# Second block of a two-block model: the conv branch's panels and the conv gate's panels run in small units inside the attention's steps

## The chip, the cores and the metric

One core of a Trainium2 chip runs the whole program in one launch. The metric is device microseconds of one execution. Engines are called TensorE (PE in the views, with PEld for its weight loads), VectorE (DVE), ScalarE (ACT), GpSimd (POOL) and SyncE (SP, which issues DMAs).

## The reference, cut to what matters

Two transformer-like blocks run one after the other on a sequence of 1024 tokens of 1024 features, in float32. The change touches the mixing part of the second block only:

```
h      = modulate(rms_norm(x), shift, scale)
proj   = h @ w_in                       # columns: bg cg u (512 each), q k v (512 each), ga gb (1024 each)
y_conv = (bg * conv3(cg * u)) @ w_proj_conv          # causal depthwise conv, 3 taps, 512 channels
A[t,s] = sigmoid(z_ts) * prod_{s<j<t} (1 - sigmoid(z_tj)),  z = q.k/8,  s < t only   # 8 heads of 64
y_attn = (A @ v) @ w_proj_attn
merged = sigmoid(ga) * y_conv + sigmoid(gb) * y_attn
x      = x + gate * rms_norm(merged @ w_out)
```

The first block lies ahead of this and both feed-forward parts (one ahead, one behind) are untouched.

## The kernel before

**Products.** Every large product is split in two: each operand is a high part in the fast float32 format (hi) and the rest (lo), and a product is three matmuls, hi by hi, hi by lo and lo by hi. `act_hi` and `act_lo` hold the normalised input with features on partitions, 8 slices of 128 features by 1024 tokens. A *panel* is 128 output features: two halves of 512 tokens, 8 slices each, three matmuls per slice, so 48 matmuls of 512 columns (24 for the two projections `w_proj_conv` and `w_proj_attn`, which contract 512 features).

**Weights.** SyncE loads a panel's weights (512 KB) to a raw buffer, GpSimd splits it into a hi and a lo slab (`Ring.split`, L390 and L393), and TensorE uses the slab. The class `Ring` holds the order: a load waits until the raw buffer has been split, a split until the slab's former panel is done. Rings R5 to R9 serve the part in question, with 2 to 4 slabs.

**Order of the mixing part.** (1) Conv: 4 steps of 3 panels (cg, u, bg; `conv_step`). VectorE multiplies u by cg, makes three tap passes over 1024 columns (L3219, L3221) and multiplies by bg; ScalarE and VectorE split the result in hi and lo. (2) Conv merge (`merge_gate`, `merge_projection`): 8 panels of ga, on which ScalarE makes the gate, and 8 half-size panels of `w_proj_conv`; VectorE multiplies them into `merged`. (3) v in token order (L1195 to L1197), and q and k of the first pair of heads (L1754 to L1756). (4) Attention. (5) Attention merge: the same as (2) with gb and `w_proj_attn`, added to `merged`. (6) Output projection.

**Attention.** There are 4 pairs of heads, and 16 *items* for each pair: 8 query tiles of 128 tokens, in the order 3, 4, 2, 5, 1, 6, 0, 7, by two heads. Query tile t has (t+1) x 128 columns of scores. An item runs through the engines: scores on TensorE (L1770, plain float32, 64 rows); for both heads of a tile the mask of its last 128 columns on VectorE (L3247); two sigmoids on ScalarE, of z and of -z (L2430, L2433); a product scan from the right and a multiplication on VectorE (L3254, L3255); the transposition of the weights on TensorE (L1785), block by block of 128, in groups of up to four blocks; the copy of each group to SBUF on ScalarE (L2441); and the product with v on TensorE (L1798), for a tile's two heads together. TensorE's order is written out by hand: step s issues the next scores, the transpositions of item s-2 (`SB_LAG_TURN`) and the v product of item s-4 (`SB_LAG_PV`). Transpositions alternate between two PSUM banks (4 and 5). In pairs 0 to 2 the steps also hold slices of the next pair's q and k panels (`sb_project`, two slices in most steps, 96 matmuls in a pair); in pair 3 there is nothing to put in.

All engines work in order; an instruction that waits holds up all behind it on its engine.

Of the kernel before, what the change touches and what calls it, by code (L numbers as in the profile page):

```python
# [7 lines left out]
F32 = mybir.dt.float32  # L8
# [38 lines left out]
CONV2_ORDER = (1, 2, 0)  # L47
# [56 lines left out]
def up_adds(n):  # L104
# [23 lines left out]
    "x_added": ("wu_done", 16), "hid_stored0": ("w_kv_in", 16), "hid_stored1": ("gdn_vec_in", 48),  # L128
}
# [21 lines left out]
def down_before(i):  # L151
# [6 lines left out]
SB_SLOTS = 4  # L158
SB_LAG_TURN, SB_LAG_PV = 2, 4
# [4 lines left out]
SB_SHARE = ((0, 1), (2, 3), (4, 5), (6, 7), (0, 1), (2, 3), (4, 5), (6, 7),  # L164
            (0, 1), (2, 3), (4, 5), (6, 7), (0, 1, 2), (3, 4, 5), (6, 7), ())
# [260 lines left out]
def two_blocks(nc, d, out):  # L426

    ctx = ExitStack()
    with ctx:
# [162 lines left out]
        cg_t = sb("c_gate", 193, [P, SEQ])  # L592
        conv2_y = sb("conv2_y", 197, [P, SEQ])
        vpad = sb("conv2_in", 203, [P, SEQ + CONV2_TAPS - 1])
        y_hi = sb("conv2_out_hi", 57, [P, CONV2_PANELS, SEQ], F32R)
        y_lo = sb("conv2_out_lo", 73, [P, CONV2_PANELS, SEQ], F32R)
        merged = sb("merged_feat", 153, [P, KD, SEQ])
        conv_gate = [sb(f"conv_gate{i}", 185 + 4 * i, [P, SEQ]) for i in range(2)]
        v2 = sb("v2_tok", 185, [P, NT, SB_HEADS, SB_DIM])
        q2 = [sb(f"q2_feat{i}", kb, [P, SEQ]) for i, kb in enumerate((17, 81))]  # L600
        k2 = [sb(f"k2_feat{i}", kb, [P, SEQ]) for i, kb in enumerate((21, 85))]
        sb_rest = [sb(f"sb_rest{i}", kb, [P, SEQ]) for i, kb in enumerate((41, 77))]
        sb_w = [sb(f"sb_weights{i}", kb, [P, w]) for i, (kb, w) in enumerate(((73, HALF), (75, HALF), (49, SEQ), (53, SEQ)))]
        sb_at = [sb(f"sb_weights_t{i}", kb, [P, HALF]) for i, kb in enumerate((201, 203, 205, 45))]
        o2 = sb("o2_feat", 57, [P, CONV2_PANELS, SEQ])
        o2_hi = sb("o2_feat_hi", 73, [P, CONV2_PANELS, SEQ], F32R)
        o2_lo = sb("o2_feat_lo", 185, [P, CONV2_PANELS, SEQ], F32R)
        attn_gate = [sb(f"attn_gate{i}", 57 + 4 * i, [P, SEQ]) for i in range(2)]
        attn_part = [sb(f"attn_part{i}", 65 + 4 * i, [P, SEQ]) for i in range(2)]
# [7 lines left out]
        R5 = Ring(sem, 3 * CONV2_PANELS, raws[:3], slab_hi[:3], slab_lo[:3], R3)  # L617
        R6 = Ring(sem, 2 * KD, raws, slab_hi, slab_lo, R5)
        R7 = Ring(sem, 4, raws, slab_hi, slab_lo, R6)
        R8 = Ring(sem, SB_HEADS, raws[:2], slab_hi[:2], slab_lo[:2], R7)  # L620
        R9 = Ring(sem, 2 * KD, raws, slab_hi, slab_lo, R8)
# [3 lines left out]
        MERGE_GATES = ((6, 0), (0, 2))  # L625
        MERGE_PROJS = ((2, 4), (4, 6))

# [16 lines left out]
        x1_spill = nc.dram_tensor("x1_spill", [NT, P, D], F32, kind="Internal").ap()  # L647
        w_in2 = d["w_in_2"][0].rearrange("(k p) n -> p k n", p=P)
# [90 lines left out]
        def _(sp):  # L739
# [176 lines left out]
            def w2_panel(col, j):  # L916

                return w_in2[:, :, bass.ds(col + j * P, P)]

            def conv_loads(i, slabs=range(3)):  # L920
                for j in slabs:
                    R5.load(sp, 3 * i, j, panel_view, w2_panel(CONV2_ORDER[j] * CONV2, i))

            conv_loads(0, range(2))
            sp.wait_ge(sem("ada_used"), N_MOD * KD + 2)
            conv_loads(0, range(2, 3))
            with sp.Fori(0, CONV2_PANELS - 1) as i:
                conv_loads(i + 1)

            def merge_loads(ring, gate_col, proj, i, slabs=range(4)):  # L930

                for j in slabs:
                    if j < 2:
                        ring.load(sp, 4 * i, j, panel_view, w2_panel(gate_col, 2 * i + j))
                    else:
                        ring.load(sp, 4 * i, j, lambda raw: raw[:, 0:HALF].rearrange("p (k n) -> p k n", n=P),
                                  proj[:, :, bass.ds((2 * i + j - 2) * P, P)])

            sp.wait_ge(sem("resid_done"), 2 * NT)
            merge_loads(R6, IN2_GA, w_pc, 0)  # L940
            with sp.Fori(0, KD // 2 - 1) as i:
                merge_loads(R6, IN2_GA, w_pc, i + 1)
            for j in range(4):
                R7.load(sp, 0, j, half_view(HALF), w_in2[:, 2 * j:2 * j + 2, IN2_V:IN2_V + HALF])
            with sp.Fori(0, SB_HEADS // 2) as i:
                R8.load(sp, 2 * i, 0, panel_view, w2_panel(IN2_Q, i))
                R8.load(sp, 2 * i, 1, panel_view, w2_panel(IN2_K, i))
            merge_loads(R9, IN2_GB, w_pa, 0, range(2))
            sp.wait_ge(sem("sb_o_done"), SB_HEADS + 2)
            merge_loads(R9, IN2_GB, w_pa, 0, range(2, 4))  # L950
            with sp.Fori(0, KD // 2 - 1) as i:
                merge_loads(R9, IN2_GB, w_pa, i + 1)
# [13 lines left out]
        def _(pool):  # L966
# [7 lines left out]
            for name, credit in (("kk_prod", 1), ("o_taken", 1), ("o_ss_done", 1), ("ada_used", 2), ("ada_read", 1), ("c2_cg_read", 1), ("c2_v_done", 1), ("c2_y_done", 1),  # L974
                                 ("m_gate_read", 2), ("m_done", 2), ("sb_o_done", 2)):
                pool.sem_inc(sem(name), credit)
# [127 lines left out]
            with pool.Fori(0, CONV2_PANELS - 1) as i:  # L1104
                for j in range(3):
                    R5.split(pool, 3 * i + 3, i + 1, j)

            def merge_splits(ring, i, slabs=range(4)):
                for j in slabs:
                    ring.split(pool, 4 * i, i, j, 1024 if j < 2 else HALF)  # L1110
# [2229 lines left out]
```

## Time and profile before

| | |
|---|---|
| three runs | 2832.59, 2834.52 and 2838.2 us |
| median | 2834.52 us |
| span of the profiled execution | 2830.2 us |
| TensorE busy | 2686.8 us, 95% of the span |
| VectorE, ScalarE, GpSimd busy | 61%, 40%, 19% |
| mean granted TensorE clock | 0.986 of full |
| chain that ended last | TensorE 80%, VectorE 10%, ScalarE 4%, GpSimd 3% |

The profiled execution is told by its span, from the first to the last instruction; no other time of its own stands on the page. A busy TensorE is not one at its peak: matmuls overlap, and a matmul of 512 columns is recorded with 0.39 us while the next starts after 0.23 us. So the cost of a matmul is read from start to start.

### The profile page before, as it was taken

To read this page: it belongs to the slowest core of one execution; us is meant where nothing else is said; L and a number is where in the kernel's file an instruction comes from. 1 tells how busy PE (TensorE), PEld (TensorE's weight loads), DVE (VectorE), ACT (ScalarE), POOL (GpSimd) and SP (SyncE) were. 2 spreads that over 40 slices of the span, in tenths; PEclk is the share of its full clock that TensorE was granted. 3 is DMA by queue.
4 is the path that set the end of the run, shared out by engine and by line. 5 is a ranking of instruction groups with operands and counts; after the bars stand their busy time and mean duration, and the time that the engine had idled before them with its cause. 6 is when DMAs were issued, how large, how long until landed. Compare 5 with 4: busy or idle time off the path is not lost.

```text
span 2830.2 us, 39461 instructions
## 1 busy us (share of the span) xinstructions
PE 2686.8 (95%) x15746; PEld 2178.5 (77%) x15746; DVE 1721.9 (61%) x1990; ACT 1133.4 (40%) x2126; POOL 540.8 (19%) x434
## 2 busy tenths in 40 slices
PE   7999998999899999999799999988998999999997
PEld 6887566877788887888588887666877888888886
DVE  3457544663877778888732003675245755578889
ACT  3323554333777763333510003554016533333333
POOL 4322001348100000000533322121356000000002
PEclk9999999999999999999899999999999999999999
DMA  3210000004266555222411111001143233243323
GB/s 133 60 30 17 10 2 24 3 27 183 92 203 202 191 191 197 106 92 75 149 45 48 49 38 38 16 8 38 45 148 111 90 119 119 99 169 119 119 105 119
DMA packets 219189, 256.81 MB, mean 91 GB/s; under 512 B 16119, under 2 KB 157710, under 8 KB 219022
## 3 DMA queue, kind: packets, MB, share of 16 engines
q1 hardware_dynamic: 206494, 210.97, 22.9%
q10 hardware_dynamic: 12528, 43.52, 3.9%
q8 instruction: 116, 1.90, 0.3%
q14 instruction: 51, 0.42, 0.0%
HBM read 204.13 MB, written 50.33 MB: 90 GB/s over the span
## 4 chain that ended last, share of the span: by engine, by line
PE 80%; DVE 10%; ACT 4%; POOL 3%; issue 2%; DMA 1%; SPq 0%; ACTq 0%; DVEq 0%; POOLq 0%
PE ps L1606 7%; PE ps L1608 7%; PE ps L1607 7%; PE ps L1176 6%; PE ps L1177 6%; PE ps L1178 6%; PE ps L1661 5%; PE ps L1662 5%; PE ps L1663 5%; PE ps L1397 3%; PE ps L1303 2%; PE ps L1195 1%; PE ps L1197 1%; PE ps L1196 1%; PE ps L1325 1%
## 5 line engine op out<-in xcount | busy, mean ns | idle before, releaser
L1661 PE MATMUL ps<-down_t_hi,down_s_hi 128*128 128x512 f32 x896 | 349.2, 390 | 4.4 <-DVE acc L3109 2.1
L1662 PE MATMUL ps<-down_t_lo,down_s_hi 128*128 128x512 f32 x896 | 348.6, 389 | 0.0
L1663 PE MATMUL ps<-down_t_hi,down_s_lo 128*128 128x512 f32 x896 | 348.6, 389 | 0.0
L985 POOL TENSOR_SCALAR mean_sq<-ssq 128x1 f32<-128x1 f32 x64 | 37.4, 585 | 1292.0 <-ACT squares_junk_ffn L1872 1242.6
L2336 ACT CAST down_s_hi<-down_a 128x2048 fp32r<-128x2048 f32 x56 | 107.2, 1915 | 370.0 <-PE ps L1663 328.3
L393 POOL TENSOR_TENSOR slab_lo<-raw,slab_hi 128x1024 fp32r<-128x1024 f32 (+2 forms) x108 | 251.8, 2331 | 9.0
L390 POOL TENSOR_SCALAR slab_hi<-raw 128x1024 fp32r<-128x1024 f32 (+2 forms) x108 | 117.6, 1089 | 649.2 <-PE ps L1178 262.3
L1606 PE MATMUL ps<-act_hi,up_hi 128*128 128x512 f32 (+1 forms) x544 | 205.6, 378 | 6.1 <-issue 3.5
L1607 PE MATMUL ps<-act_lo,up_hi 128*128 128x512 f32 (+1 forms) x544 | 204.8, 377 | 0.0
L1608 PE MATMUL ps<-act_hi,up_lo 128*128 128x512 f32 (+1 forms) x544 | 204.8, 376 | 0.0
L1661 PEld LDWEIGHTS ps<-down_t_hi,down_s_hi 128*128 128x128 f32 x896 | 168.2, 188 | 42.2 <-issue 7.0
L1663 PEld LDWEIGHTS ps<-down_t_hi,down_s_lo 128*128 128x128 f32 x896 | 168.2, 188 | 35.0
L1662 PEld LDWEIGHTS ps<-down_t_lo,down_s_hi 128*128 128x128 f32 x896 | 168.2, 188 | 34.4
L1176 PE MATMUL ps<-act_hi,slab_hi 128*128 128x512 f32 x448 | 176.0, 393 | 10.0 <-DVE act_lo L2514 8.2
L1177 PE MATMUL ps<-act_lo,slab_hi 128*128 128x512 f32 x448 | 175.5, 392 | 0.0
L1178 PE MATMUL ps<-act_hi,slab_lo 128*128 128x512 f32 x448 | 175.3, 391 | 0.0
L1606 PE MATMUL ps<-t_ops_t,up_hi 128*128 128x512 f32 (+1 forms) x408 | 157.3, 385 | 4.0 <-ACT up_temp L2200 2.0
L1608 PE MATMUL ps<-t_ops_t,up_lo 128*128 128x512 f32 (+1 forms) x408 | 153.9, 377 | 0.0
L1607 PE MATMUL ps<-t_ops_t,up_hi 128*128 128x512 f32 (+1 forms) x408 | 153.8, 377 | 0.0
L2297 ACT COPY up_part<-ps 128x512 f32<-128x512 f32 (+1 forms) x96 | 54.9, 572 | 228.7 <-PE ps L1608 228.7
L3071 DVE TENSOR_TENSOR down_s_lo<-down_a,down_s_hi 128x2048 fp32r<-128x2048 f32 x56 | 128.1, 2287 | 28.2 <-ACT down_s_hi L2336 28.2
L3071 DVE TENSOR_TENSOR down_t_lo<-down_b,down_t_hi 128x2048 fp32r<-128x2048 f32 x56 | 127.9, 2285 | 0.0
(365 smaller groups left out, 6097.9 us busy)
## 6 DMA issues: line engine op xcount, KB each, us to landing
down_a<-hid_spill SPq DMA_DIRECT2D x32, 1024.0 KB, 6.7
hid_spill<-up_hid ACTq DMA_DIRECT2D x30, 1024.0 KB, 6.1
raw<-in_w_in SPq DMA_DIRECT2D x56, 512.0 KB, 3.8
w_ada<-in_w_ada SPq DMA_DIRECT2D x48, 512.0 KB, 3.8
raw<-in_w_out SPq DMA_DIRECT2D x32, 512.0 KB, 3.7
up_raw<-in_w_up SPq DMA_DIRECT2D x16, 1024.0 KB, 5.3
down_b<-in_w_down SPq DMA_DIRECT2D x16, 1024.0 KB, 6.7
up_raw<-in_w_mlp_in SPq DMA_DIRECT2D x16, 1024.0 KB, 5.3
```

The costliest lines, as they stand in the source:

```text
L390: pool.tensor_scalar(self.hi[s][:, 0:width], self.raw[r][:, 0:width], 1.0, 0.0, ALU.mult, ALU.add)\
L393: pool.tensor_tensor(self.lo[s][:, 0:width], self.raw[r][:, 0:width], self.hi[s][:, 0:width].bitcast(F32), ALU.subtract).then_inc(self.spl ...
L1176: pe.matmul(o, hi[:, w], a_hi[:, k, cols], start=(k == 0), stop=False)
L1177: pe.matmul(o, hi[:, w], a_lo[:, k, cols], start=False, stop=False)
L1178: mm = pe.matmul(o, lo[:, w], a_hi[:, k, cols], start=False, stop=(k == nk - 1))
L1606: pe.matmul(out, up_hi[slot][:, k, :], hi, start=((p in (1, 2, 5) or (u, p) == (FFN_STEPS - 1, 3)) and k == 0), stop=False, skip_group_che ...
L1607: pe.matmul(out, up_hi[slot][:, k, :], lo, start=False, stop=False, skip_group_check=True)
L1608: mm = pe.matmul(out, up_lo[slot][:, k, :], hi, start=False, stop=(k == 3), skip_group_check=True)
L1661: pe.matmul(out, ops["s_hi"][:, k, cols], ops["t_hi"][:, k, :], start=first, stop=False, skip_group_check=True)
L1662: pe.matmul(out, ops["s_hi"][:, k, cols], ops["t_lo"][:, k, :], start=False, stop=False, skip_group_check=True)
L1663: mm = pe.matmul(out, ops["s_lo"][:, k, cols], ops["t_hi"][:, k, :], start=False, stop=last, skip_group_check=True)
L3071: dve.tensor_tensor(ops[side + "_lo"], (down_a, down_b)[n][sources[n]], ops[side + "_hi"].bitcast(F32), ALU.subtract)\
```

## The change

Everything of stages (1) to (4) is put in a new order.

- **Ahead of the attention** only q and k of pair 0 are left, with the turn of the second half of the tokens between their halves, and v. Weights for the whole part come through ring R5 with three slabs.
- **In the attention** there is one list of 26 panels (`MID_PANELS`): cg, u and bg of the four conv steps with q and k of pairs 1 to 3 between them, and then the 8 panels of ga. They are 52 halves, each of 8 units of three matmuls, 416 units in all, shared out evenly over 66 steps (64 items and the two steps of lag): 6 or 7 in each. The halves use PSUM banks 5 and 7 by turns.
- **Order within a step** on TensorE: first group of transpositions, 3 units, second group if there is one, 2 units, the v product (even steps), scores, the remaining 1 or 2 units. Transpositions now have one bank (4): each group waits for ScalarE's copy of the group before it. The copies go to six SBUF buffers where there were four.
- **ScalarE** reads the halves of cg, q, k and ga at the end of the step in which they end, behind the step's sigmoids and copies; ga's gate is now a sigmoid (before: tanh of half the value, with 1 added on VectorE and a factor 0.5 at the end). **VectorE** reads u and bg, behind the step's scan, product and mask, and makes the conv's tap passes behind the second half of u. The mask for the next tile is always behind the second head's product.
- **Through DRAM:** each of the 4 conv outputs and of the 8 gates (512 KB each) is stored from ScalarE's queue one step after it is complete. The conv output is read back at the end of the attention, and split in hi and lo there; each gate is read back for its merge panel.
- **Behind the attention:** all 8 gb panels with the 8 panels of `w_proj_attn`, in pairs, and then the 8 panels of `w_proj_conv`. Weights come through ring R9 with two slabs (before: four).

Core of the diff (SBUF places, semaphore counts and old code left out):

```diff
+MID_PANELS = tuple(x for c in range(CONV2_PANELS) for x in (("cg", c), ("u", c), ("bg", c)) + ((("q", c + 1), ("k", c + 1)) if c + 1 < SB_PAIRS else ()))
+MID_PANELS += tuple(("ga", x) for x in range(KD))
+MID_HALVES = tuple((kind, x, h) for kind, x in MID_PANELS for h in range(2))
+MID_BANKS = (5, 7)
+MID_BY_DVE = ("u", "bg")
+MID_STEPS = SB_STEPS + SB_LAG_TURN
+MID_UNITS = KD * len(MID_HALVES)
+def mid_first_unit(step):
+    return MID_UNITS * min(step, MID_STEPS) // MID_STEPS
+def mid_ended(step):
+    return range(mid_first_unit(step) // KD, mid_first_unit(step + 1) // KD)
...
             # SyncE
+            for n, (kind, x) in enumerate(MID_PANELS):
+                R5.load(sp, 0, MID_FIRST + n, panel_view, w2_panel(MID_COLUMN[kind], x))
...
+            for p in range(KD):
+                R9.load(sp, 0, conv_slab(p), narrow_view, w_pc[:, :, p * P:(p + 1) * P])
+                sp.wait_ge(sem("m_done"), KD + p - 1)
+                sp.dma_start(conv_gate[p % 2][:], ga_d[p]).then_inc(sem(f"ga_in{p % 2}"), 16)
...
             # TensorE
+            def sb_step(step):
+                i, s = divmod(step, SB_ITEMS)
+                unit, end = mid_first_unit(step), mid_first_unit(step + 1)
+                if step >= SB_LAG_TURN:
+                    pair, item = divmod(step - SB_LAG_TURN, SB_ITEMS)
+                    sb_turn(pair, item, 0)
+                    mid_units(unit, unit + 3)
+                    if sb_pieces(item) == 2:
+                        sb_turn(pair, item, 1)
+                    mid_units(unit + 3, unit + 5)
+                    unit += 5
+                if step >= SB_LAG_PV and s % 2 == 0:
+                    pair, item = divmod(step - SB_LAG_PV, SB_ITEMS)
+                    sb_outputs(pair, item // 2)
+                if step < SB_STEPS:
+                    if s % SB_ROUND < 2:
+                        sb_scores(i, s // 2 + 1, s % 2)
...
+                mid_units(unit, end)
...
             # ScalarE
+            def sb_step(step):
+                i, s = divmod(step, SB_ITEMS)
+                if step < SB_STEPS:
+                    sb_betas(i, s, i - 1 if i else None)
+                if SB_LAG_TURN <= step < MID_STEPS:
+                    sb_weights_out(*divmod(step - SB_LAG_TURN, SB_ITEMS))
...
+                for n in mid_ended(step):
+                    mid_take_by_act(n)
+                for c in range(CONV2_PANELS):
+                    if step == mid_end_step(("bg", c, 1)) + 1:
+                        conv_store(c)
+                for x in range(KD):
+                    if step == mid_end_step(("ga", x, 1)) + 1:
+                        gate_store(x)
...
             # VectorE
+            def sb_step(step):
+                i, s = divmod(step, SB_ITEMS)
+                if step < SB_STEPS:
+                    sb_weights(i, s)
+                    if s % 2 and s + 1 < SB_ITEMS:
+                        sb_mask(i, s // 2 + 1)
+                    elif s % 2 and i + 1 < SB_PAIRS:
+                        sb_mask(i + 1, 0)
+                for n in mid_ended(step):
+                    if MID_HALVES[n][0] in MID_BY_DVE:
+                        conv_take(MID_HALVES[n])
+                    if MID_HALVES[n][0] == "u" and MID_HALVES[n][2]:
+                        conv_taps(MID_HALVES[n][1])
```

## Rows read from the trace of the kernel before

**Rows 1.** TensorE's steady panels: timeline, 1480 to 1500: start, us, engine, line, operation

```profile
1479.66 0.39 PE L1176 MATMUL ps<-act_hi,slab_hi 128*128 128x512 f32 x1
...
1499.83 0.39 PE L1178 MATMUL ps<-act_hi,slab_lo 128*128 128x512 f32 x1
```

**Rows 2.** Windows, pair 3 of the attention: busy us and counts by engine, clock, DMA

```profile
1900.00:1920.00 20.00, 15.43 (x136) 9.95 (x136) 17.45 (x19) 14.60 (x35) 2.70 (x1) 1.00 0.01 1
```

**Rows 3.** Waits of TensorE, 1560 to 2120: line, releaser, total us, times, longest

```profile
PE ps L1770 <- ACT sb_rest L2433: 9.9, 7, 1.8
PE ps L1798 <- ACT o_feat L2447: 5.1, 7, 1.1
...
PE ps L1195 <- DVE merged_feat L3238: 1.5, 1, 1.5
```

**Rows 4.** Timeline of TensorE: the attention's ends and the gate panel within

```profile
1736.18 1.99 PE L1770 MATMUL ps<-k_feat,q_feat 64*128 64x512 f32 x8
...
1944.68 0.50 PE L1176 MATMUL ps<-act_hi,slab_hi 128*128 128x512 f32 x1 [1.79 <-ACT sb_rest L2433]
...
1955.83 0.44 PE L1798 MATMUL ps<-sb_weights_t,v_tok 128*64 128x128 f32 x4
...
1959.20 1.53 PE L1798 MATMUL ps<-sb_weights_t,v_tok 128*64 128x128 f32 x24 [0.73 <-ACT sb_weights_t L2441]
1960.66 0.50 PE L1176 MATMUL ps<-act_hi,slab_hi 128*128 128x512 f32 x1
```

**Rows 5.** Timeline of TensorE: steps of pair 1, 1804 to 1813

```profile
1804.15 1.13 PE L1770 MATMUL ps<-k_feat,q_feat 64*128 64x512 f32 x4
1805.21 0.50 PE L1754 MATMUL ps<-act_hi,slab_hi 128*128 128x512 f32 x1
1805.54 0.39 PE L1755 MATMUL ps<-act_lo,slab_hi 128*128 128x512 f32 x1
...
1808.08 0.71 PE L1785 MATMUL ps<-consts,sb_weights 128*128 128x128 f32 x5
1808.72 0.70 PE L1770 MATMUL ps<-k_feat,q_feat 64*128 64x256 f32 x4
1809.35 0.50 PE L1754 MATMUL ps<-act_hi,slab_hi 128*128 128x512 f32 x1
...
1810.62 0.39 PE L1756 MATMUL ps<-act_hi,slab_lo 128*128 128x512 f32 x1
1810.94 1.31 PE L1798 MATMUL ps<-sb_weights_t,v_tok 128*64 128x128 f32 x20
1812.18 0.55 PE L1785 MATMUL ps<-consts,sb_weights 128*128 128x128 f32 x3
1812.48 0.47 PE L1754 MATMUL ps<-act_hi,slab_hi 128*128 128x512 f32 x1
```

**Rows 6.** Groups of ScalarE in the attention, by shape: busy us, mean ns, idle before

```profile
L2430 ACT ACTIVATE sb_weights<-ps 128x512 f32<-128x512 f32 x48 | 29.4, 614 | 3.5 <-DVE ps L3247 3.5
...
L2441 ACT COPY sb_weights_t<-ps 128x512 f32<-128x512 f32 x48 | 27.6, 591 | 51.2 <-PE ps L1785 51.0
```

**Rows 7.** Groups of VectorE in the attention, by shape

```profile
L3254 DVE TENSOR_TENSOR_SCAN sb_rest<-sb_rest 128x1024 f32<-128x1024 f32 x8 | 21.2, 2644 | 4.6 <-ACT sb_rest L2433 4.6
...
L3255 DVE TENSOR_TENSOR sb_weights<-sb_weights,sb_rest 128x1023 f32<-128x1023 f32 x8 | 11.7, 1468 | 0.3
```

**Rows 8.** Groups of VectorE in the conv stage, by shape

```profile
L3219 DVE TENSOR_SCALAR conv_y<-conv_in,vec_cols 128x1024 f32<-128x1024 f32 x4 | 11.1, 2776 | 0.6 <-DVE conv_in L3216 0.3
...
L3221 DVE SCALAR_TENSOR_TENSOR conv_y<-conv_in,vec_cols,conv_y 128x1024 f32<-128x1024 f32 x8 | 10.3, 1285 | 1.2 <-DVE conv_y L3221 0.2 <-DVE conv_y L3219 0.2
```

**Rows 9.** Groups of GpSimd from conv to attention, by shape

```profile
L393 POOL TENSOR_TENSOR slab_lo<-raw,slab_hi 128x1024 fp32r<-128x1024 f32 x32 | 78.8, 2463 | 2.7
L390 POOL TENSOR_SCALAR slab_hi<-raw 128x1024 fp32r<-128x1024 f32 x31 | 38.5, 1243 | 325.3 <-issue 175.0 <-PE ps L1178 119.4 <-PE ps L1197 30.9
```

**Rows 10.** DMA issues of the page: queue, kind, count, KB each, us to landing

```profile
raw<-in_w_in SPq DMA_DIRECT2D x56, 512.0 KB, 3.8
```

More of the change, by code:

```diff
@@ L939, in _ @@
[L939 to L942, printed above, removed]
-            for j in range(4):
[L944 to L952, printed above, removed]
+                return w_in2[:, :, col + j * P:col + (j + 1) * P]
+            def narrow_view(raw):
+                return raw[:, 0:HALF].rearrange("p (k n) -> p k n", n=P)
+            R5.load(sp, 0, 0, panel_view, w2_panel(IN2_Q, 0))
@@ new lines, in _ @@
+            for n in range(2):
+                R5.ready(pe, 0, n)
+                panel(R5.hi[n], R5.lo[n], act_hi, act_lo, (2 * n, 2 * n + 1), KD, (sem("panel_half"), R5.used), (0,),
+                      None if n else as_split("n3", 0))
+            turn("n3", acc, 1, scaled("n3", 1))
+            for n in range(2):
+                panel(R5.hi[n], R5.lo[n], act_hi, act_lo, (2 * n, 2 * n + 1), KD, (sem("panel_half"), R5.used), (1,),
+                      None if n else as_split("n3", 1))
@@ L1760, in sb_scores, with mid_units @@
+            def mid_units(first, last):
+                for m in range(first, last):
+                    mid_unit(*divmod(m, KD))
             def sb_scores(i, u, f):
@@ L1837, in _, with attn_gate_panel @@
-            merge(R9, 1, o2_hi, o2_lo)
+                    elif s % SB_ROUND == 3 and s + 1 < SB_ITEMS:
+                        sb_scores(i, s // 2 + 1, 0)
+                    elif s % SB_ROUND == 3 and i + 1 < SB_PAIRS:
+                        sb_scores(i + 1, 0, 0)
+                mid_units(unit, end)
+            sb_scores(0, 0, 0)
+            for step in range(MID_STEPS):
+                sb_step(step)
+            def attn_gate_panel(p, halves=(0, 1)):
+                j = attn_gate_slab(p)
+                slot = j % R9.nslab
+                R9.ready(pe, 0, j)
+                if p >= 2:
+                    pe.wait_ge(sem("m_gate_read"), p - 1)
+                b = 2 * (p % 2)
+                panel(R9.hi[slot], R9.lo[slot], act_hi, act_lo, (b, b + 1), KD, (None, R9.used), halves)
@@ new lines, in _ @@
+            pe.wait_ge(sem("sb_at_done"), SB_GROUPS * SB_PAIRS)
+            pe.wait_ge(sem("sb_o_done"), SB_HEADS + 2)
+            pe.wait_ge(sem("o2_split"), CONV2_PANELS)
+            for p in range(KD):
+                if p and p % 2 == 0:
+                    attn_gate_panel(p)
+                    attn_gate_panel(p + 1)
+                if p >= 2:
+                    pe.wait_ge(sem("m_done"), p - 1)
+                merge_panel(attn_slab(p), p, o2_hi, o2_lo)
+            pe.wait_ge(sem("c2_split"), CONV2_PANELS)
@@ L1840, in gate_row @@
+            for p in range(KD):
+                pe.wait_ge(sem("m_done"), KD + p - 1)
+                merge_panel(conv_slab(p), p, y_hi, y_lo)
             def gate_row(run):
@@ L3309, in _ @@
+            dve.wait_ge(sem("m_done"), KD)
+            for p in range(KD):
+                conv_merge(p)
+                if p:
+                    merged_low(p - 1)
+            merged_low(KD - 1)
             dve.wait_ge(sem("gate_row_prod"), 1)
```

505 lines of the change are left out of this document (236 added, 269 removed).

## The prediction

> **What bounds the kernel now.** I read the page's busy shares and chain first (both in the table ahead): TensorE is busy 95% of the span and holds 80% of the chain, so only time in which TensorE does not stream can be won. Next the timeline of TensorE's steady panels [rows 1]: 90 matmuls start from 1479.66 to 1499.83, 89 intervals of 0.2266 us, without a gap. Conv panels, gate panels and projections all run like this; moving them wins nothing by itself. Then the windows of the attention: in pair 3, which has no panels to put in, TensorE is busy 15.4 of 20 us and VectorE 17.5 [rows 2]. There VectorE's scans set the pace. Last the waits [rows 3]: TensorE's largest in this part are all the attention's, for ScalarE's sigmoids (9.9 us) and its copies of the outputs (5.1 us). The conv merge adds one wait of 1.5 us.
>
> **The change part by part.** The counts of matmuls stay as they are. I compare what the reordered work takes before and after.
>
> *Before.* The attention runs from its first score at 1736.18 to the first gate matmul at 1944.68, and, behind half a gate panel, from 1955.83 to 1960.66 [rows 4]: 208.5 + 4.8 = 213.3 us. The work that will move into it is 12 conv panels and 8 ga panels, 960 matmuls at 0.2266 us [rows 1]: 217.5 us. With the wait of 1.5 us [rows 3]: **432.3 us**.
>
> *After,* TensorE's own work from start to start [rows 5, 4]:
> - Panels: 416 units, 1248 matmuls. From the second matmul at 1805.54 to the transpositions at 1808.08 there are 11 at 0.231 us; I take 0.230: 287.0 us. (At 0.2266 it would be 4.2 us less.)
> - Each run of units starts slower: 0.33 us to the second matmul (1805.21 to 1805.54), 0.10 more than usual. Runs: a step has two of them, and three where transpositions come in two groups (half the steps): some 162, where the old attention has 12 in each of three pairs, 36. 16.2 us.
> - The last matmul ahead of a v product takes 0.32 (1810.62 to 1810.94), 0.09 more. I take the same ahead of scores: 32 + 32 places, 5.8 us.
> - v products: 20 records take 1.24 us (1810.94 to 1812.18), 24 take 1.46 (1959.20 to 1960.66), so 0.055 each and 0.14 a run: 576 records in 32 runs, 36.2 us.
> - Scores: 512 columns 1.06 us (1804.15 to 1805.21), 256 columns 0.63 (1808.72 to 1809.35), so 0.215 for 128 columns and 0.20 a piece: 144 blocks in 48 pieces, 40.6 us.
> - Transpositions: 0.128 us a block where scores follow (five from 1808.08 to 1808.72), 0.10 where panels follow (three in 0.30 from 1812.18). After the change panels always follow: 288 x 0.10 = 28.8 us. (At 0.128: 8.1 more.)
>
> Sum **414.6 us**, 17.7 less than before. A check: by these prices the old attention's work is 184.6 us (288 panel matmuls 66.2, run starts 3.6, places ahead of v 1.1, v 36.2, scores 40.6, transpositions 36.9), so 28.7 of its 213.3 us are waits and refills. The change removes 28.7 + 1.5, and pays 17.3 for more switching, 3.3 for the slower panel rate, less 8.1 for the cheaper transpositions. It is a small difference of larger terms.
>
> *What is late next.* A step is now 414.6 / 66 = 6.3 us on TensorE. The longest item costs VectorE 2.64 + 1.47 us [rows 7] and ScalarE four sigmoids and two copies of about 0.6 [rows 6], so neither is the bound. What is left is order. **The single transposition bank:** a second group waits for the copy of the first, which has 9 matmuls (2.2 us) and its own 0.4 as cover. On ScalarE the copy stands behind the sigmoids of the step, and these behind the reads of the halves that ended in the step before. With a half that ends in the step's last unit, ScalarE does one read, two sigmoids and the copy, 4 x 0.6 us: just covered. **The mask:** it now stands behind the second head's product, and the next tile's sigmoids wait for it. I went through the ends of the 52 halves. Two end in the last unit of a step with long items where this chain is not covered (steps 22 and 46): 0.5 and 1.5 us. Once VectorE is loaded: the second half of u of panel 2 ends in step 30, so steps 30 and 31 hold two items of 4.1 us, half reads of about 0.6 each, and three taps of 2.8 + 1.3 + 1.3 us [rows 8], some 15 us against 12: 3 us. Sum 5 us; lower bound 0; upper bound 0.5 us at each of the 32 second groups, 16 us, from a further sigmoid or read that is not covered.
>
> *Costs taken at nothing, with their cover.* The 12 stores: ScalarE only issues them; the buffers are next written at least two steps (12 us) later, against 3.8 us to landing for 512 KB [rows 10]. The issue itself stands on ScalarE ahead of the next step's sigmoids; uncovered, a few tenths each. Reading the conv output back, 2 MB, an estimated 4 x 3.8 = 15 us, lies beside 24 us of gate panels and the last v product; without these it would show in full. GpSimd splits 26 panels there instead of 6; a slab takes 1.24 + 2.46 us [rows 9], and a panel lasts 16 units, over 15 us with what lies between. Two slabs in the attention merge: a gate panel's split has 24 x 0.2266 = 5.4 us of a projection as cover. VectorE's conv merge has a multiplication, an addition and a split of 1024 columns for each panel, about 1.3 us each by rows 8, in 5.4. At the end SyncE's queue counts: the first `w_out` slab's load stands behind the last gate's load, which waits for panel 5's merge. From the end of that panel: about 3 us of merge, 3.8 to land, 3.7 to split, 10.5, against two panels, 10.9: I put 1 us there (0 to 3).
>
> A rule that speaks against this change: the Trainium skill (TensorEngine Tiling (Array Packing), Key Properties) says that changing the tiling mode drains TensorE, and scores (64 rows) and v products (64 columns) lie between full-size units far more often now. The rows above show such changes at 0.09 to 0.10 us, and these are in the sum. With its TensorE page's drain of some 128 columns' time on top for each of about 130 more mode changes, an estimated 7 us, the gain would halve; the rows show both directions of the change and leave no place for that.
>
> **Total:** -17.7 + 5 + 1 = -11.7 us. The profiled execution's span is 2830.2 us and the median of the runs 2834.5; the 4.3 us between them lie around the work that changes, so I apply the difference to the median: 2822.8, rounded **2823 us**.
>
> **Rivals.**
> - *All of it comes home (2816 us).* No late copies, panels at 0.2266: 17.7 + 4.2 gone, 2812.6 at best. For it: ScalarE and VectorE are below half busy in a step of 6.3 us. Against: engines work in order. Chance 0.13.
> - *ScalarE in lockstep, slower (2850 us).* Place: the second group of transpositions, 32 steps. If ScalarE starts a step's sigmoids only when the last unit of the step before is read, and these wait for a mask that is late as in step 46 (1.5 us) in the 16 steps behind a long tile and 0.5 us late in the other 16, that is 32 us in place of 5: -17.7 + 32 + 1 = +15. It decides from 0.5 us in each of the 32 steps on. For it: the old waits for sigmoids are of this kind, up to 1.8 us at a time [rows 3]. Against: most halves end in the middle of a step. Chance 0.14.
> - *VectorE is held up by GpSimd (2829 us).* A tap pass with one tensor input took 2.78 us where one with two took 1.29 [rows 8]; GpSimd was splitting slabs in that stage. If a slab's subtraction of 2.46 us [rows 9] falls on the product or scan ahead of a mask, the next tile is late by so much. 26 splits of 3.7 us in 414 us cover 23% of the time: of the 32 items of long tiles some 7, 2.5 us each, of which I count a third as already covered by slack: about 6 more on top of 5. Chance 0.13. The Trainium skill (SBUF — State Buffer, SBUF: two separate sides) calls this an exclusive lock for a whole instruction, which is the worst case here; no row here shows one instruction blocked by another one by one.
> - *Transpositions stay at 0.128, and the switches eat the rest (2831 us).* -11.7 + 8.1: within what can be told from none. For it: the 0.10 rests on short groups. Chance 0.08.
>
> The forecast itself, 2817 to 2829, has 0.52.
>
> **How the numbers follow.** About 0.2% (5.7 us) can be told from no change: faster is below 2828.8, slower above 2840.2. Faster: most of the forecast (0.48), all of the first rival (0.13), half of the third (0.06) and a little of the fourth (0.01): 0.68. Slower: most of the second, 0.13. Same: the rest, 0.19. The range goes from the best case, 2812, to 2840, where 3 us of stalls at the end and 16 us at the second groups meet the dear transpositions (-17.7 + 16 + 3 + 8.1 is +9.4) in good part; it leaves out about 0.13 above and 0.05 below.
>
> **What would show it.** TensorE's waits between its first score and the last v product fall from about 25 us to under 8; from the first score to the first gb panel it takes 415 to 425 us; second groups of transpositions wait for `sb_weights_t` rarely; the largest single wait stands near step 32. The clock stays full in all windows of the attention. Wrong would be: waits of transpositions for ScalarE or VectorE in most steps (lockstep), runs of units that start later than 0.33 us (switching), or a gap ahead of the conv merge or of the first `w_out` slab.

## The result, and the profile after

The changed kernel takes **2812.36 us** (median of 4 runs, 2811.23 to 2813.24) where the kernel before takes 2833.56 (4 runs, 2831.8 to 2838.2): a ratio of 0.9919, 95% interval 0.9907 to 0.9931, so about 21 us or 0.8% faster. The profiled execution's span is 2810.0 us, before 2830.2. The direction was forecast; of the gain, -11.5 was forecast and -21.2 came.

All numbers below are start-to-start times on TensorE. The part of [rows 4], with the panels that move into it, cost 432.3 us before. The same work after is read from these rows of TensorE's timeline (start, us, engine, line, operation, tile): the first score, the first gb gate panel, the last v product (24 records) and what follows it.

```profile
1471.14 1.99 PE L1785 MATMUL ps<-k_feat,q_feat 64*128 64x512 f32 x8
...
1879.78 0.39 PE L1217 MATMUL ps<-act_hi,slab_hi 128*128 128x512 f32 x1
...
1885.31 1.53 PE L1819 MATMUL ps<-sb_weights_t,v_tok 128*64 128x128 f32 x24
1886.77 0.50 PE L1217 MATMUL ps<-act_hi,slab_hi 128*128 128x512 f32 x1
```

1879.78 - 1471.14 is 408.6, and 1886.77 - 1885.31 is 1.5: 410.1 us, against 419.6 forecast (414.6 and 5 of stalls). Three waits behind it add 3.1 where 1 was forecast. They, and all that is left of the 25 us of waits of [rows 3] and their like, stand in the view of TensorE's waits from 1420 to 2075 (line, who released it, total us, times, longest):

```profile
PE ps L1217 <- POOL slab_lo L428: 1.8, 2, 1.6
PE ps L1804 <- ACT sb_weights_t L2506: 1.7, 2, 1.5
PE ps L1584 <- POOL slab_lo L428: 1.3, 1, 1.3
```

The row in the middle is the attention's: the transpositions (L1804) waited twice for ScalarE's copy out of their only bank, 1.45 and 0.23 us. No score waits for a sigmoid any more. The other two are the conv merge and the output projection, which waited for GpSimd's split slabs.

The windows that answer to [rows 2] (busy us of PE, PEld, DVE, ACT and POOL with counts, granted clock, DMA share, GB/s). The first is an ordinary one, the second holds the wait of 1.45 us, the third lies in pair 3:

```profile
1560.00:1580.00 20.00, 20.00 (x108) 14.34 (x105) 11.36 (x12) 6.60 (x15) 5.69 (x3) 1.00 0.09 27
1660.00:1680.00 20.00, 18.55 (x101) 13.26 (x98) 15.49 (x14) 4.81 (x10) 5.84 (x3) 1.00 0.09 27
1840.00:1860.00 20.00, 20.00 (x102) 14.76 (x101) 6.97 (x9) 7.19 (x19) 0.11 (x1) 1.00 0.22 80
```

TensorE is busy all of pair 3's window, where it was busy 15.43 of 20 us before, and VectorE fell from 17.45 to 6.97 there (10.34 and 3.83 in the windows 1820:1840 and 1860:1880): the same scans are spread over more time. The clock is full in all three.

In the kernel before it was not full everywhere. Two windows of its attention show 0.91, and in the second a run of scores takes 2.08 us that takes 1.13 in [rows 5]:

```profile
1840.00:1860.00 20.00, 17.80 (x128) 12.43 (x126) 15.25 (x14) 12.16 (x29) 5.55 (x2) 0.91 0.09 27
1930.00:1950.00 20.00, 15.79 (x119) 11.28 (x116) 13.62 (x15) 10.55 (x29) 0.00 (x0) 0.91 0.00 1
```

```profile
1936.68 2.08 PE L1770 MATMUL ps<-k_feat,q_feat 64*128 64x512 f32 x4
```

In each of the two windows the clock was at half (1.2 GHz) for 3.4 us. So the idle time that the change removes had a second price: without waits, the scores cost 43.4 us in that attention and 40.4 in the changed one.

What the changed order pays is in the rows of one step, to be held against [rows 5]:

```profile
1481.77 0.39 PE L1763 MATMUL ps<-act_hi,slab_lo 128*128 128x512 f32 x1
1482.00 0.60 PE L1804 MATMUL ps<-consts,sb_weights 128*128 128x128 f32 x4
1482.35 0.48 PE L1761 MATMUL ps<-act_hi,slab_hi 128*128 128x512 f32 x1
1482.66 0.40 PE L1762 MATMUL ps<-act_lo,slab_hi 128*128 128x512 f32 x1
...
1495.38 0.27 PE L1804 MATMUL ps<-consts,sb_weights 128*128 128x128 f32 x1
1495.40 0.47 PE L1761 MATMUL ps<-act_hi,slab_hi 128*128 128x512 f32 x1
1495.72 0.39 PE L1762 MATMUL ps<-act_lo,slab_hi 128*128 128x512 f32 x1
```

A run of panels still starts slowly (1482.35 to 1482.66, 0.31; forecast 0.33). But four transpositions between two panels move the next start by only 0.35 us (1482.00 to 1482.35), and one alone by 0.02 (1495.38 to 1495.40). The forecast had 0.40 and 0.10.

By kind, without waits: panels with run starts and the places ahead of scores and v 308.0 (forecast 309.0), scores 40.4 (40.6), v products 36.3 (36.2), transpositions **23.7 (28.8)**; waits in the attention **1.7 (5)**, waits at the end **3.1 (1)**. That is 413.2 against 420.6, so 19.1 less than before. On the spans 20.2 are missing: a wait of 0.7 for `v_tok` is gone too, the stretch after the output projection's start is 0.9 longer, and 1.4 us are the clock's at the start of this part, ahead of the attention. There panels ran 0.43 us apart (half clock) up to 1403.62 before and up to 1400.84 after, behind the same wait of 8.21 us. It varies from run to run (x3 below has it as long as before), so I don't count it to the change.

### The profile page after: what moved, and what is told of

Its sections match the earlier page's. It is cut to its first block, busy times and chain, and to the rows that moved or that the text cites. A ratio compares the mean times of both kernels' runs of the same rounds, so it can differ in the third digit from the quotient of the medians.

```text
span 2810.0 us, 39071 instructions
## 1 busy us (share of the span) xinstructions
PE 2688.0 (96%) x15746; PEld 2169.7 (77%) x15746; DVE 1731.8 (62%) x1998; ACT 1139.4 (41%) x2138; POOL 541.7 (19%) x434
## 4 chain that ended last, share of the span: by engine, by line
PE 80%; DVE 10%; POOL 3%; ACT 2%; issue 2%; DMA 2%; SPq 0%; ACTq 0%; DVEq 0%; POOLq 0%
PE ps L1647 7%; PE ps L1648 7%; PE ps L1649 7%; PE ps L1702 5%; PE ps L1704 5%; PE ps L1703 5%; PE ps L1761 4%; PE ps L1217 3%; PE ps L1219 3%; PE ps L1218 3%; PE ps L1763 3%; PE ps L1762 3%; PE ps L1438 3%; PE ps L1344 2%; PE ps L1236 1%
## 5 line engine op out<-in xcount | busy, mean ns | idle before, releaser
L1763 PE MATMUL ps<-act_hi,slab_lo 128*128 128x512 f32 x416 | 163.7, 393 | 0.0
L1762 PE MATMUL ps<-act_lo,slab_hi 128*128 128x512 f32 x416 | 162.6, 391 | 0.0
L3341 DVE TENSOR_TENSOR_SCAN sb_rest<-sb_rest 128x512 f32<-128x512 f32 (+7 forms) x64 | 103.2, 1613 | 84.4 <-ACT sb_rest L2498 84.2
```

Of the source, the lines that this page charges most:

```text
L1762: pe.matmul(o, R5.hi[ring_slab][:, w], act_lo[:, k, cols], start=False, stop=False)
L1763: mm = pe.matmul(o, R5.lo[ring_slab][:, w], act_hi[:, k, cols], start=False, stop=(k == KD - 1))
```

## The experiments

My theory: the gain is TensorE's idle time at the attention's dependent places (pair 3, the ends of tiles), filled with panels that depend on none of it; and the rest of the forecast's gap is the price of switching. Its rivals are named in each expectation. Each run is compared with the kernel before on the same chip (2836.64 us beside the runs x0 to x3, 2834.66 beside x4 to x7). This table splits the stretch from the first score to the start of the last v product by kind (us, good to 0.1; the panels here with the 24 matmuls of the gate panel between):

| kernel | panels | scores, v | transpositions | waits | sum |
|---|---|---|---|---|---|
| after | 313.6 | 75.2 | 23.7 | 1.7 | 414.2 |
| x2_no_rest_run | 307.4 | 75.2 | 27.6 | 2.8 | 412.9 |
| x4_no_cover | 313.4 | 75.2 | 33.7 | 29.4 | 451.7 |
| x5_turn_ahead | 302.0 | 75.2 | 34.1 | 0 | 411.4 |
| x6_combined | 306.1 | 75.1 | 27.1 | 0 | 408.4 |
| x1_pair3_empty | 309.0 | 81.9 | 33.9 | 24.5 | 449.4 |
| x7_pair3_two_banks | 308.9 | 76.7 | 29.8 | 16.9 | 432.3 |

**x0_after: the changed kernel again.**

> The changed kernel once more, beside the next three on one chip. Every theory: 2812 us, 21 below the kernel before. It is the mark for the others.

2810.51 us (4 runs, 2806.49 to 2811.12), ratio 0.9908 (0.9892 to 0.9925). The attention's stretch is 414.18 us, 0.01 from the first profile's 414.17. The waits behind it are 0.56 and 1.34 us here, 1.9 in place of 3.1.

**x1_pair3_empty: the same panels, but all in the first three pairs.** Pair 3's steps get no panels, as before the change; the single bank for transpositions stays.

```diff
-    return MID_UNITS * min(step, MID_STEPS) // MID_STEPS
+    return MID_UNITS * min(step, 3 * SB_ITEMS) // (3 * SB_ITEMS)
...
-                    mid_units(unit, unit + 3)
+                    mid_units(unit, min(unit + 3, end))
```

(and the q and k panels of pair 3 stand behind the fourth conv step in place of the third, so that they don't overwrite those still in use; in pair 3 the tiles come in the order 3, 4, 2, 7, 1, 6, 0, 5 in all these kernels, the one before included)

> The 416 units are spread over the first 48 steps (8 or 9 in each) instead of 66; pair 3 of the attention has none, as in the kernel before (q and k of pair 3 stand behind the last conv step, so that they don't overwrite those in use). Theory A, the gain is time in which TensorE waited and now has panels to run, most of it in pair 3: there 44.6 us from the first score to the gate panel before, about 26 of them work. So 16 to 24 us slower than the changed kernel (the upper end if second groups of transpositions wait for the single bank without panels in between): about 2831. Rival B, the gain is spread over all pairs (waits of pairs 0 to 2 and cheaper transpositions): 4 to 8 us slower, about 2818.

2846.25 us (5 runs, 2844.99 to 2849.19), ratio 1.0037 (1.0022 to 1.0051): slower than before the change. The stretch grew by 35.2, half as much again as the theory's upper end of 24, which had waits for the single bank in it. TensorE's waits in pair 3, 1840 to 1925:

```profile
PE ps L1804 <- ACT sb_weights_t L2506: 17.4, 11, 4.4
PE ps L1804 <- DVE sb_weights L3342: 4.9, 3, 2.0
PE ps L1785 <- ACT sb_rest L2498: 0.4, 2, 0.2
```

The largest is the copy out of the one bank: with nothing between two groups of transpositions, the second waits for the copy of the first. Where ScalarE is free for that copy the wait is 0.68 us (at 1870.07). The longest waits have more in them. There ScalarE's copy stands behind sigmoids that wait for a mask on VectorE, which is the lockstep of the prediction's second rival, in a pair without panels to cover it:

```profile
1881.65 0.38 ACT L2495 ACTIVATE sb_weights<-ps 128x256 f32<-128x256 f32 x1 [4.76 <-DVE ps L3334]
...
1882.19 0.59 ACT L2506 COPY sb_weights_t<-ps 128x512 f32<-128x512 f32 x1
...
1882.84 1.11 PE L1804 MATMUL ps<-consts,sb_weights 128*128 128x128 f32 x4 [4.37 <-ACT sb_weights_t L2506]
```

And the windows there show a clock that fell:

```profile
1850.00:1870.00 20.00, 13.73 (x97) 8.32 (x97) 13.87 (x14) 11.46 (x27) 2.91 (x2) 0.84 0.19 67
1870.00:1890.00 20.00, 13.13 (x71) 7.10 (x71) 9.94 (x10) 8.49 (x21) 0.00 (x0) 0.73 0.00 0
```

So the miss has two parts, the empty steps and the bank; x7 was made to part them.

**x7_pair3_two_banks: x1, and in pair 3 the transpositions alternate between two banks** (the second is free there, since no panel writes it).

```diff
-                if SB_GROUPS * i + g:
+                if i == SB_PAIRS - 1 and g:
+                    if g == 1:
+                        pe.wait_ge(sem("proj_read"), MID_READ)
+                    pe.wait_ge(sem("sb_at_done"), SB_GROUPS * i + g - 1)
+                elif SB_GROUPS * i + g:
                     pe.wait_ge(sem("sb_at_done"), SB_GROUPS * i + g)
...
-                    mm = pe.transpose(ps[:, 4, (b % 4) * P:(b % 4 + 1) * P],
+                    mm = pe.transpose(ps[:, 4 + (g % 2 if i == SB_PAIRS - 1 else 0), (b % 4) * P:(b % 4 + 1) * P],
```

> As the run with the empty pair 3, but there the transpositions alternate between two banks again (the panels' bank 5 is free by then), as in the kernel before. It parts the two causes in that run's 36 us. Theory A, without panels pair 3 costs what it did before, 44.6 us against about 26 of work, some 16 to 20 us of the 36, and the rest is the single bank without cover: about 2829. Rival D, the 36 us are all missing panels (and the lower clock that comes with them), the bank costs nothing: about 2846.

2829.32 us (10 runs, 2825.83 to 2831.53), ratio 0.998 (0.997 to 0.9989). The stretch is 18.2 us longer than after, and 17.0 shorter than x1's. TensorE's waits, 1420 to 2075, and a window of pair 3:

```profile
PE ps L1808 <- ACT sb_weights_t L2510: 7.8, 6, 2.2
PE ps L1808 <- DVE sb_weights L3346: 6.2, 4, 2.2
PE ps L1785 <- ACT sb_rest L2502: 2.8, 2, 1.7
```

```profile
1860.00:1880.00 20.00, 14.22 (x115) 8.86 (x115) 15.44 (x17) 14.38 (x36) 0.00 (x0) 0.91 0.00 1
```

This is the place in which the change earns its time: panels moved into the attention as in the changed kernel, but kept out of pair 3, leave a gain of 0.2%. TensorE is busy 14.22 of 20 us there, much as in [rows 2], beside 15.44 of VectorE and 14.38 of ScalarE, each waiting for the other. The theory's size (16 to 20) holds once the bank is out of the way. The other 17.0 of x1 belong to the bank together with the lower clock (by the table 7.6 of waits, 5.2 of scores and v products and 4.1 of transpositions, both unchanged in number); I did not part these two.

**x4_no_cover: the two groups of transpositions of a step next to each other,** with all five units behind them.

```diff
                     sb_turn(pair, item, 0)
-                    mid_units(unit, unit + 3)
                     if sb_pieces(item) == 2:
                         sb_turn(pair, item, 1)
-                    mid_units(unit + 3, unit + 5)
+                    mid_units(unit, unit + 5)
```

> The second group of transpositions stands directly behind the first, with all 5 units behind both; it waits for the copy of the first in the one bank without cover. Theory A, ScalarE runs ahead of TensorE and has nothing else to do when the first group is ready: the bare way from the first group through the copy is left, 0.68 us of wait as in pair 3 of the run with the empty pair, in 32 steps: 22 us slower than the changed kernel, about 2833. Rival C, lockstep: ScalarE is still at the reads and sigmoids of the step, 2 us a time: some 60 us slower, about 2870.

2849.48 us (4 runs, 2844.46 to 2851.1), ratio 1.0048 (1.0029 to 1.0066). The waits and the first two groups of a step:

```profile
PE ps L1804 <- ACT sb_weights_t L2505: 29.3, 32, 3.5
```

```profile
1517.47 0.60 PE L1804 MATMUL ps<-consts,sb_weights 128*128 128x128 f32 x4
1518.75 0.44 PE L1804 MATMUL ps<-consts,sb_weights 128*128 128x128 f32 x2 [0.68 <-ACT sb_weights_t L2505]
```

The stretch grew by 37.5, between the two expectations (22 and 60) and nearer to the first. All 32 second groups wait, 23 of them 0.68 us: the copy, and nothing queued ahead of it. The other nine are longer, up to 3.52. Beside 29.3 of waits the transpositions themselves cost 10 more, most of it (32 x 0.25) because a wait counts from a group's recorded end, 0.60 us behind its start for four blocks, where the next matmul used to start after 0.35. So the nine matmuls that the change puts between the groups are worth 37.5 us, more than the whole gain.

**x2_no_rest_run: one run of units fewer in a step.** The units that stood behind the scores go ahead of them, so that the next step's transpositions follow scores or v products directly.

```diff
-                    mid_units(unit + 3, unit + 5)
-                    unit += 5
+                    mid_units(unit + 3, end)
+                    unit = end
```

> The last 1 or 2 units of a step run with the units ahead of the v product and the scores instead of behind them: some 64 runs of units less. Theory A, TensorE is the bound in every step and a run's start costs 0.09 us: 64 x 0.09 = 5.8 us faster than the changed kernel, about 2806.5. Rival C, the units behind the scores are cover that the next step's mask and transpositions need: the 5.8 come back as waits, 2812 to 2818.

2810.12 us (4 runs, 2808.28 to 2810.36), ratio 0.9904 (0.9888 to 0.9921): no different from x0. Expected were -5.8. The panels did lose 6.2, as the price of a run start says (0.10 us by some 60). But the transpositions took 3.9 of it back and the large wait grew to 2.8 (+1.1). Neither expectation holds as it stands. Where they were behind a panel they now stand behind scores:

```profile
1491.54 0.92 PE L1785 MATMUL ps<-k_feat,q_feat 64*128 64x384 f32 x4
1492.38 0.66 PE L1804 MATMUL ps<-consts,sb_weights 128*128 128x128 f32 x4
1492.80 0.47 PE L1761 MATMUL ps<-act_hi,slab_hi 128*128 128x512 f32 x1
```

0.42 us for four, where it was 0.35 behind a panel. And the large wait cost more than its length: behind it panels start 0.43 us apart, which is half clock, where they are 0.23 apart elsewhere.

```profile
1670.38 1.11 PE L1804 MATMUL ps<-consts,sb_weights 128*128 128x128 f32 x4 [2.76 <-ACT sb_weights_t L2506]
...
1671.71 0.63 PE L1762 MATMUL ps<-act_lo,slab_hi 128*128 128x512 f32 x1
1672.14 0.63 PE L1763 MATMUL ps<-act_hi,slab_lo 128*128 128x512 f32 x1
```

The price of a group behind scores was the first sign that a group has no price of its own, and x5 was made to test it.

**x5_turn_ahead: transpositions directly ahead of scores and v products,** all panels of a step in one run where there is one group.

```diff
-                    sb_turn(pair, item, 0)
-                    mid_units(unit, unit + 3)
                     if sb_pieces(item) == 2:
+                        sb_turn(pair, item, 0)
+                        mid_units(unit, unit + 5)
                         sb_turn(pair, item, 1)
-                    mid_units(unit + 3, unit + 5)
+                    else:
+                        mid_units(unit, unit + 5)
+                        sb_turn(pair, item, 0)
```

> Where a step has one group of transpositions it stands behind the 5 units, directly ahead of the v product or the scores; where it has two, the second does, and the 5 units between them are one run. 64 fewer runs of units and 64 fewer places where a panel is followed by scores or a v product. Theory A', the price of a group of transpositions hangs on its neighbours: 0.11 us a block, less 0.085 ahead of a panel, plus 0.09 ahead of scores: 64 groups x 0.17 = 10.9 us dearer, 64 run starts and 64 places at 0.09 = 11.6 us cheaper: within 2 us of the changed kernel's attention (414 us from the first score to the last v product). Rival, a price per block as in the prediction (0.128 instead of 0.100 for 160 blocks, 4.5 us): 7 us shorter.

2808.04 us (4 runs, 2806.29 to 2809.21), ratio 0.9901 (0.9883 to 0.9919). The stretch is 2.8 shorter, between the two expectations: panels -11.6, transpositions +10.4, waits -1.7.

```profile
1488.19 0.60 PE L1804 MATMUL ps<-consts,sb_weights 128*128 128x128 f32 x4
1488.71 0.92 PE L1785 MATMUL ps<-k_feat,q_feat 64*128 64x384 f32 x4
...
1491.06 0.60 PE L1804 MATMUL ps<-consts,sb_weights 128*128 128x128 f32 x4
1491.41 0.48 PE L1761 MATMUL ps<-act_hi,slab_hi 128*128 128x512 f32 x1
```

The same four blocks cost 0.52 us ahead of scores and 0.35 ahead of a panel, 2.35 us later in the same step. The price by neighbour is shown; and as it rises by nearly what the saved switches give, the order of the pieces in a step is worth only 1 to 4 us of TensorE's own work (after 412.5 without waits, x5 411.4, x2 410.1; x6, with x2's order and no stretch at half clock, 408.4).

**x3_conv_prefetch: SyncE's queue.** Each conv merge's slab, and the first `w_out` slab, is loaded ahead of the gate load that waits for an earlier panel's merge.

```diff
+            R9.load(sp, 0, conv_slab(0), narrow_view, w_pc[:, :, 0:P])
             for p in range(KD):
-                R9.load(sp, 0, conv_slab(p), narrow_view, w_pc[:, :, p * P:(p + 1) * P])
+                if p + 1 < KD:
+                    R9.load(sp, 0, conv_slab(p + 1), narrow_view, w_pc[:, :, (p + 1) * P:(p + 2) * P])
+                else:
+                    projection_load(R10, w_out2, 0)
                 sp.wait_ge(sem("m_done"), KD + p - 1)
...
-            for m in range(16):
+            for m in range(1, 16):
```

> SyncE issues each w_proj_conv slab's load one panel earlier, ahead of the wait for the merge that frees the gate's buffer, and the first w_out slab ahead of the last such wait. Theory A, the two waits for GpSimd's split in the conv merge (1.59 and 0.22 us) and the one ahead of the output projection (1.34 us) come from loads that stand behind that wait in SyncE's queue: 3.1 us faster than the changed kernel, about 2809.3, and the three waits are gone. Rival: the splits are late because GpSimd and VectorE hold each other up, not because the load is late: within 0.5 us of the changed kernel, waits remain.

2808.64 us (4 runs, 2805.82 to 2811.8), ratio 0.9898 (0.9881 to 0.9914). From the last v product to the output projection it takes 170.27 us, in the changed kernel 174.13 in one profile and 172.8 in the other, and the three waits for `slab_lo` are gone. So the profile shows 2.5 to 3.9 us, about the 3.1 that theory A gave. The medians differ by 1.9, which the spread of the runs doesn't tell from none; x3's profiled run had 1.4 us more of the half clock (74.8 us from the first panel to the first score, 73.4 to 73.6 in the other profiles with the new order). What it mends can be seen in the changed kernel's own timeline:

```profile
2021.57 0.38 SPq L416 DMA_DIRECT2D raw<-in_w_proj_conv  x1
...
2028.02 0.62 POOL L425 TENSOR_SCALAR slab_hi<-raw 128x512 fp32r<-128x512 f32 x1 [8.01 <-DMA raw<-in_w_proj_conv]
2028.72 1.26 POOL L428 TENSOR_TENSOR slab_lo<-raw,slab_hi 128x512 fp32r<-128x512 f32 x1
2030.13 0.47 PE L1217 MATMUL ps<-conv_out_hi,slab_hi 128*128 128x512 f32 x1 [1.59 <-POOL slab_lo L428]
```

GpSimd sat idle for 8.01 us until the slab landed; the load was issued at 2021.57, late, behind a gate's load in the queue.

**x6_combined: x2 and x3 together, and VectorE's three conv taps one step later,** so that the mask of the long items doesn't stand behind them.

```diff
+                for c in range(CONV2_PANELS):
+                    if step == mid_end_step(("u", c, 1)) + 1:
+                        conv_taps(c)
                 for n in mid_ended(step):
...
-                    if MID_HALVES[n][0] == "u" and MID_HALVES[n][2]:
-                        conv_taps(MID_HALVES[n][1])
```

> No rest run, the loads of the conv merge one panel earlier, and VectorE's tap passes one step later, behind the next step's scan, product and mask. Theory A, the one large wait that is left in the attention (1.45 us in the changed kernel, 2.76 us without the rest run, in step 32) is the mask behind the taps that follow u of panel 2: it goes. The attention takes 410 us (414.2 in the changed kernel), the merge 170.3 (173 to 174): 7 us faster than the changed kernel, about 2804. Rival: the wait in step 32 has another cause (the scan itself, or the reading of bg) and stays: about 2807.

**2802.76 us** (4 runs, 2799.99 to 2804.36), ratio 0.9878 (0.9859 to 0.9897): 9.6 us below the changed kernel's first median, 7.8 below the second, and the best of all. TensorE waits for nothing from 1473 to 2052. The window that held the largest wait:

```profile
1660.00:1680.00 20.00, 20.00 (x120) 14.71 (x118) 17.88 (x15) 5.57 (x11) 7.94 (x4) 1.00 0.19 50
```

The attention's stretch is 408.4 and the merge 170.3 (expected: 410 and 170.3). In x2 this place alone waited 2.8 us. Of what differs from x2 only the taps' place touches these steps (the loads come 350 us later), so the mask behind the taps is shown as the wait's cause. How long that chain is depends on GpSimd too. In the changed kernel VectorE works without a gap from 1657.97 to the mask at 1669.01:

```profile
1657.97 2.09 DVE L3342 TENSOR_TENSOR sb_weights<-sb_weights,sb_rest 128x1023 f32<-128x1023 f32 x1
1659.08 3.24 POOL L428 TENSOR_TENSOR slab_lo<-raw,slab_hi 128x1024 fp32r<-128x1024 f32 x1
...
1660.70 2.17 DVE L3326 TENSOR_SCALAR conv_y<-conv_in,vec_cols 128x1024 f32<-128x1024 f32 x1
...
1667.87 1.22 DVE L3342 TENSOR_TENSOR sb_weights<-sb_weights,sb_rest 128x1023 f32<-128x1023 f32 x1
```

The product takes 2.09 us beside GpSimd's split of a slab and 1.22 without it, the first tap 2.17 and, without a split beside it (at 1743.96), 0.76. These 2.3 us are more than the wait of 1.45. No run takes them out alone.

## Where the prediction held, and the step that failed

The forecast change of -11.5 us is little more than half of the measured -21.2. The mechanism held; two terms of the sum were too dear, the transpositions above all, and one was missing.

- **What bounds the kernel, and what is won:** right. The old attention's idle time (28.7 us by the prediction's check, which has some 3 us of the lower clock in it) is nearly all won, and most of it lay in pair 3: without its panels (x7) 18.2 of the gain go.
- **Panels, run starts, scores, v products:** right, 384.7 us against 385.8. Run starts are 0.323 us (159 of them; forecast 0.33, some 162), panels within a run 0.230.
- **The step that failed is the transpositions at 0.10 a block,** 28.8 us; they measured 23.7, or 0.082. The price was read from groups behind a v product (1812.18 in [rows 5]). In the changed kernel all stand between two panels, and there a group of n costs about 0.11n - 0.085: 0.02 for one, 0.35 for four. Behind scores or v products it is 0.06 more (x2), ahead of them 0.11n + 0.09 (x5). 96 groups of 288 blocks give 31.7 - 8.2 = 23.5. This is 5.1 of the 7.4 us by which the work came out below the forecast (413.2 for 420.6). The prediction went wrong in taking one price per block, from the neighbours of the old order, and in keeping only a dearer one as the other end. The trace of before has one single group between two panels that would have shown it, four in 0.36 us, on the kernel before's timeline of TensorE:

```profile
1742.95 0.60 PE L1785 MATMUL ps<-consts,sb_weights 128*128 128x128 f32 x4
1743.31 0.48 PE L1754 MATMUL ps<-act_hi,slab_hi 128*128 128x512 f32 x1
```

- **Stalls in the attention:** forecast 5 us, measured 1.7; 3.3 of the same 7.4. The place was right: the largest stands at 1671.14, (1671.14 - 1471.14) / 6.26 us is step 32, and it is the mask behind the taps (x6). It was half as long as forecast. The forecast's 3 us took the first tap at 2.8, a price with GpSimd's part in it. Nothing stood at step 22, and 0.23 us at step 48 where 1.5 was forecast for step 46.
- **End:** 1 us forecast, 3.1 measured (2.1 the other way; 1.9 in x0). The `w_out` slab cost 1.34 where 1 was put. The conv merge's own slabs (1.59 and 0.22) are a term that the prediction doesn't have: it counts the cover of 5.4 us for the attention merge's splits, and in the conv merge only VectorE's work. Their load stood behind a gate's load that waits (x3).
- **Its signs:** the attention's waits (under 8), the second groups and the clock came as it said. The first score to the first gb panel took 408.6 us, not 415 to 425, and a gap ahead of a conv merge panel and of the first `w_out` slab, named as a sign of being wrong, was there.
- **A reading:** what lies between 1944.68 and 1955.83 in the kernel before is a whole gate panel of 48 matmuls, not half of one. No sum uses it.
- **The rivals.** *All of it comes home* (2816) was nearest, and half of its reason held: late copies cost only 1.7 us. The other half did not, panels stayed at 0.230. That the time came out at its best case, 2812.6, is chance: that sum has the transpositions at 0.10. *ScalarE in lockstep* fell for the changed kernel: two waits in all, and most of x4's second groups wait for little more than their own copy; x1 shows it where the panels are missing. *Transpositions stay at 0.128* fell. *GpSimd holds up VectorE* is there, though it cost little:

```profile
1671.90 0.69 DVE L3342 TENSOR_TENSOR sb_weights<-sb_weights,sb_rest 128x511 f32<-128x511 f32 x1
...
1677.52 3.17 POOL L428 TENSOR_TENSOR slab_lo<-raw,slab_hi 128x1024 fp32r<-128x1024 f32 x1
1678.54 2.71 DVE L3342 TENSOR_TENSOR sb_weights<-sb_weights,sb_rest 128x511 f32<-128x511 f32 x1
```

The same product takes 0.69 us alone and 2.71 while GpSimd subtracts: it ends at 1681.25, 0.56 behind the subtraction's end at 1680.69. Another at 1773.14 shows the same (2.68). VectorE had slack to take it in these two places. The rule that the prediction names here, an exclusive lock for a whole instruction (the Trainium skill, SBUF — State Buffer, SBUF: two separate sides), agrees with these rows. Its price in the kernel's time is at most the 1.45 us of the one large wait, on whose chain 2.3 us of it lie (x6's rows above).

- **The rule on mode changes** (the Trainium skill, TensorEngine Tiling (Array Packing), Key Properties: a change drains TensorE) would have halved the gain with a drain of some 128 columns' time each, by the prediction's estimate from the Trainium skill (TensorE: Matmul & The Clock Gate, Step-by-step: what each phase is for: the last column needs some 128 cycles to leave the array). No such time is left over: panels, scores and v products came within 1.1 us of the rows' prices.

## What to carry to other kernels

Independent matmuls are worth most in the stage that has none, and between two dependent groups that share one bank: there they hide the copy, and taking them away (x1, x4) costs more than the whole change brings. Price a small operation by what stands before and behind it, from rows with the same neighbours, and where the trace has none leave the lower bound open. When a short wait stands at the end of a chain, look at what stretched the chain's own instructions. When loads and waiting loads share a queue, put the loads that wait for nothing ahead; this, one run of panels fewer in a step and one step's delay for long VectorE work gave another 8 to 10 us here.

## What was new about the hardware

- A group of transpositions between full-size panels costs less than its blocks: one block moved the next start by about 0.025 us, and each further one by 0.11. The panel run behind it starts slowly (0.32 in place of 0.23), so that a group of n and that start together cost about 0.11n + 0.01.
- In x1 the granted clock fell to 0.84 and 0.73 in windows in which TensorE was busy 13.7 and 13.1 of 20 us; with 14.2 busy in x7 it was 0.91, and in the changed kernel's attention, full but for 1.7 us, 1.00. In the kernel before it was 0.91 with 17.80 busy and 1.00 with 15.43, so these shares alone don't order it. Behind x2's one wait of 2.76 us it was at half (1.2 GHz), behind the changed kernel's wait of 1.45 us it was full. A wait can thus cost more than its own length: scores and v products were 9% dearer in x1 than in the changed kernel.
- VectorE's products and GpSimd's subtractions stretch each other: 0.69 to 2.7 us for the one, and 2.4 to 3.2 for the other. A tap pass with one tensor input went from 0.76 to 2.72 (at 1580.33) in the same way.
